# A two-layer hybrid encoder: layer two's first tiles taken through layer one's normalisation, and its first projections begun inside layer one's steps

### What is the reference?

```
# layer A, per stream
u = rms_norm(x, a_norm) @ a_w_in;  xb, gate = split(u)
xc = causal_conv(xb, width 4)
r, i = sigmoid(xc @ wa + ba), sigmoid(xc @ wx + bx)        # 4 blocks of 256
a = exp(8 * r * log_sigmoid(lam)); b = sqrt(1 - a*a) * i * xc
h[t] = a[t] * h[t-1] + b[t]
x1 = x + (h * silu(gate)) @ a_w_out
# shared K and V, then layer B
k, v = split(rms_norm(x1, kv_norm) @ w_kv); k = rms_norm(k, k_norm)
q, g = split(rms_norm(x1, b_norm) @ b_w_in); q = rms_norm(q, q_norm) / 8
o = sink_softmax(q k^T - slope * dist over own and 2 earlier chunks of 64) @ v
y = x1 + (o * silu(g)) @ b_w_out
```

### What was edited?

Tiles 0 to 2 of x1 become a twelfth group of the pipeline: they are loaded into the x buffers, their square sums, roots and norms run at steps 78 to 84, and their transposes go into the second transposed x buffer at steps 86 to 88. For that the x buffers move out of layer one's region, and layer two's buffers are laid out anew over what is free early. The projections of tile 1 are issued on TensorE at steps 90 and 94; the prologue is at 88 (91 on VectorE), and iterations 0 to 2 stand at steps of their own on each engine. The last six half tiles of layer one alternate between two output banks. The output weight arrives in eight pieces, issued from the end of the last scan on. The norms of group 1 are moved to steps 1 to 4, the constants' loads to step 4, the decay tables four steps later, and the third x weight piece is issued before the first transposes have landed.

```diff
@@ -37,23 +37,31 @@
 NX1, NAH = 6, 4
-S_PRO, S_IT = 94, {95: 0, 97: 1, 100: 2}
+IT_SP, IT_PE, IT_ACT, IT_DVE = {92: 0, 93: 1, 97: 2}, {89: 0, 95: 1, 98: 2}, {94: 0, 95: 1, 96: 2}, {94: 0, 96: 1, 98: 2}
+PE_Q1, PE_G1 = 90, 94
+PRO_SP, PRO_ACT, PRO_DVE, PRO_POOL = 88, 88, 91, 88
 
...
 SSQ_AT, ROOT_AT, RECIP_AT, NORM_AT, TURN_AT, XSL_AT = {}, {}, {}, {}, {}, {}
-for _k in range(1, NBLK):
-    _r = {1: 3, 2: 10}.get(_k, 8 * (_k - 1))
+for _k in range(1, NBLK + 1):
+    _r = {1: 1, 2: 9}.get(_k, 8 * (_k - 1))
     ROOT_AT[_r] = _k
-    RECIP_AT[_r + 1] = _k
+    RECIP_AT[_r + (_k > 1)] = _k
     _lite = _k <= FULL0
     for _i in range(3):
-        SSQ_AT[_r - 2 + _i] = 3 * _k + _i
-        NORM_AT[_r + _i + (1 if _lite else 2)] = 3 * _k + _i
-        TURN_AT[_r + _i + (1 if _k < 3 else 2 if _lite else 4)] = 3 * _k + _i
-        if _k + 1 < NBLK:
-            XSL_AT[_r + _i + (1 if _k < 3 else 3)] = 3 * (_k + 1) + _i
+        SSQ_AT[3 * _k + _i] = 1 if _k == 1 else _r - 2 + _i
+        NORM_AT[3 * _k + _i] = _r + _i + (1 if _lite else 2)
+        TURN_AT[3 * _k + _i] = _r + _i + (1 if _k < 3 else 2 if _lite else 4 if _k < NBLK else 6)
+        if _k < NBLK:
+            XSL_AT[3 * (_k + 1) + _i] = _r + _i + (1 if _k < 3 else 3)
 JOB_LOAD = [_s for _s in range(5, 56) if _s % 8 in (5, 7, 1)][:NJOB]
 JOB_MUL = [_s + 3 for _s in JOB_LOAD]
+
+
+def at(table, s):
+    return [q for q in sorted(table) if table[q] == s]
+
+
 PIECE_AT = [_s for _s in range(8, 56) if _s % 8 in (6, 7, 0)][:16]
@@ -115,6 +123,8 @@
     Wkv = sb("Wkv", [128, NCH, 256], BF16)
+    XS = [sb("XS%d" % i, [128, D]) for i in range(3)]
+    XNK = [sb("XNK%d" % i, [128, D], BF16) for i in range(3)]
     e0 = ExitStack()
@@ -152,19 +160,21 @@
     LWORDS = (NTI + NLA + NA2 + NSG) * W + NHG * W // 2 + 2 * D + NCH * D // 2
-    PAD = sb("PAD", [128, LWORDS - (2 * D + D + D + 512 + 4 * D)])
-    X1 = [sb("X1_%d" % i, [128, D]) for i in range(NX1)]
-    SGB = [sb("SGB%d" % i, [128, D]) for i in range(3)]
-    XNB = sb("XNB", [128, D], BF16)
-    X1T = [sb("X1T%d" % i, [128, D], BF16) for i in range(3)]
+    sb("PAD", [128, LWORDS - (2 * D + D + D + 512 + 4 * D)])
     SQ = sb("SQ", [128, D + 128])
     QN = sb("QN", [128, D], BF16)
-    QNT = [sb("QNT%d" % i, [128, D], BF16) for i in range(3)]
     K2 = sb("K2", [128, NAH, 2, 2, 128], BF16); VA = sb("VA", [128, NAH, 2, 65], BF16)
...
     KD = sb("KD", [128, 2, 2, 128], BF16)
+    sb("PADX", [128, 4 * D - (D + 128 + D // 2 + 1024 + 260 + 256 + 65 + 128 + 256 + 256)])
+    X1 = XS + [sb("X1_%d" % i, [128, D]) for i in range(3, NX1)]
+    SGB = [sb("SGB%d" % i, [128, D]) for i in range(3)]
+    QNT = [sb("QNT%d" % i, [128, D], BF16) for i in range(3)]
+    sb("PADQ", [128, NCH * PITCH // 2 - 3 * D // 2])
+    XNB = XNK[0]
+    X1T = [XNK[1], XNK[2], sb("X1T2", [128, D], BF16)]
 
@@ -229,6 +239,9 @@
 
+    def out_bank(w):
+        return PG[1] if w >= 30 and w % 2 else PW
+
     def job(j):
@@ -248,9 +261,13 @@
         def load_xs(q):
-            src, n = (xs[:, :], NS) if sample_tile(q) else (xt[q * 128:(q + 1) * 128, :], 128)
+            src, n = (xs[:, :], NS) if sample_tile(q) else (xt[q * 128:(q + 1) * 128, :] if q < NTILE else None, 128)
             if q >= 3:
                 e.wait_ge(s_nrm, q - 2)
+            if q >= NTILE:
+                v = q - NTILE
+                e.wait_ge(s_x1st[v % 2], 16 * (v // 2 + 1))
+                src = x1d[v * 128:(v + 1) * 128, :]
             e.dma_start(out=XS[q % 3][:n, :], in_=src).then_inc(s_xsl[q % 3], 16)
@@ -295,45 +312,38 @@
         load_xs(5)
-        e.dma_start(out=DISTM[:, :], in_=distm).then_inc(s_dist, 16)
-        e.dma_start(out=GK[:, :], in_=knorm.partition_broadcast(128)).then_inc(s_const, 16)
-        e.dma_start(out=GQ8[:, :], in_=qnorm.partition_broadcast(128)).then_inc(s_const, 16)
-        e.dma_start(out=SINKE[:, :], in_=sinks.partition_broadcast(128)).then_inc(s_const, 16)
-        e.dma_start(out=KM[:, 0:2], in_=kmask[:, 0:2]).then_inc(s_const, 16)
-        e.dma_start(out=KM[:, 2:3], in_=flag.partition_broadcast(128)).then_inc(s_const, 16)
-        e.dma_start(out=sk[0:128 - NS, :], in_=ck[NS:128, :]).then_inc(s_const, 16)
+
+        def load_consts():
+            e.dma_start(out=DISTM[:, :], in_=distm).then_inc(s_dist, 16)
+            e.dma_start(out=GK[:, :], in_=knorm.partition_broadcast(128)).then_inc(s_const, 16)
+            e.dma_start(out=GQ8[:, :], in_=qnorm.partition_broadcast(128)).then_inc(s_const, 16)
+            e.dma_start(out=SINKE[:, :], in_=sinks.partition_broadcast(128)).then_inc(s_const, 16)
+            e.dma_start(out=KM[:, 0:2], in_=kmask[:, 0:2]).then_inc(s_const, 16)
+            e.dma_start(out=KM[:, 2:3], in_=flag.partition_broadcast(128)).then_inc(s_const, 16)
+            e.dma_start(out=sk[0:128 - NS, :], in_=ck[NS:128, :]).then_inc(s_const, 16)
 
...
             elif v == NX1:
-                e.wait_ge(s_xnb, 1)
+                e.wait_ge(s_nrm, NTILE + 1)
             e.dma_start(out=X1[v % NX1][:, :], in_=x1d[v * 128:(v + 1) * 128, :]).then_inc(s_x1l[v % NX1], 16)
...
         def turn_x1(v):
-            if v >= 3:
+            if v < 5:
+                e.wait_ge(s_xnt[v - 2], 16 * (NBLK + 1))
+            else:
                 e.wait_ge(s_kv, v - 2)
-            if v >= 4:
                 e.wait_ge(s_gbb, v - 3)
-            e.wait_ge(s_xnb, v + 1)
+            e.wait_ge(s_xnb, v - 2)
             e.dma_start_transpose(out=v3(X1T[v % 3]), in_=XNB[:, :]).then_inc(s_x1t[v % 3], 16)
...
         def prologue():
-            e.wait_ge(s_gb, GF)
-            e.wait_ge(s_i, NG)
-            e.wait_ge(s_nrm, NTILE)
             e.wait_ge(s_x, NG)
...
             e.dma_start(out=sv[0:128 - NS, :], in_=cv[NS:128, :]).then_inc(s_ckv, 16)
-            load_x1(0)
-            load_x1(1)
-            e.wait_ge(s_kdc, 1)
-            e.dma_start_transpose(out=K2C[:, :, :, :].rearrange("p k r t -> p (k r) t"),
-                                  in_=KD[:, :, :, :].rearrange("p k r t -> p (k r t)")).then_inc(s_k2c, 16)
-            turn_x1(0)
-            turn_x1(1)
 
@@ -342,7 +352,15 @@
                 e.dma_start_transpose(out=v3(OGT), in_=OG[:, :]).then_inc(s_ogt, 16)
-            if f + 2 < NV:
+            if f == 0:
+                e.wait_ge(s_kdc, 1)
+                e.dma_start_transpose(out=K2C[:, :, :, :].rearrange("p k r t -> p (k r) t"),
+                                      in_=KD[:, :, :, :].rearrange("p k r t -> p (k r t)")).then_inc(s_k2c, 16)
+                e.wait_ge(s_gb, GF)
+            if f == 0:
+                for v in range(3, NX1):
+                    load_x1(v)
+            if 4 <= f and f + 2 < NV:
                 load_x1(f + 2)
@@ -362,7 +380,7 @@
                 e.dma_start(out=vd_, in_=VOUT[:n, :]).then_inc(s_kvst, 16)
-            if f + 2 < NV:
+            if 1 <= f and f + 2 < NV:
                 turn_x1(f + 2)
@@ -392,16 +414,17 @@
                     load_xr(m + 2)
-            if s == S_PRO:
+            if s == PRO_SP:
                 prologue()
-            if s in S_IT:
-                iteration(S_IT[s])
-        e.wait_ge(s_cst, 8)
-        e.wait_ge(s_hst, 2)
-        e.dma_start(out=pst, in_=CST[0][:, :, :].rearrange("p c j -> p (c j)")).then_inc(s_cstd, 16)
-        e.dma_start(out=sst, in_=CST[1][:, :, :].rearrange("p c j -> p (c j)")).then_inc(s_cstd, 16)
+            if s in IT_SP:
+                iteration(IT_SP[s])
         for i in range(3, NV + 3):
             iteration(i)
+            if i == 4:
+                e.wait_ge(s_cst, 8)
+                e.wait_ge(s_hst, 2)
+                e.dma_start(out=pst, in_=CST[0][:, :, :].rearrange("p c j -> p (c j)")).then_inc(s_cstd, 16)
+                e.dma_start(out=sst, in_=CST[1][:, :, :].rearrange("p c j -> p (c j)")).then_inc(s_cstd, 16)
         e.wait_ge(s_const, 16 * NCONST)
@@ -417,6 +440,13 @@
         e.transpose(PW[:, 0:120], PVR[:120, :], IDF[:120, :120]).then_inc(s_pset, 1)
+
+        def first_proj(P, c0, done):
+            for half in range(2):
+                for kc in range(NCH):
+                    ins = e.matmul(P[:, half * 512:(half + 1) * 512], XNT[1][:, kc, X0 + 128:X0 + 256],
+                                   WinB[:, kc, c0 + half * 512:c0 + (half + 1) * 512], start=(kc == 0), stop=(kc == NCH - 1))
+            ins.then_inc(done, 1)
 
@@ -456,9 +486,14 @@
 
+            def xcol(kc):
+                if f < 3:
+                    return XNT[1][:, kc, X0 + 128 * f:X0 + 128 * f + 128]
+                return v3(X1T[f % 3])[:, kc, :]
+
             def proj(P, half, c0, done):
                 for kc in range(NCH):
-                    ins = e.matmul(P[:, half * 512:(half + 1) * 512], v3(X1T[f % 3])[:, kc, :],
+                    ins = e.matmul(P[:, half * 512:(half + 1) * 512], xcol(kc),
                                    WinB[:, kc, c0 + half * 512:c0 + (half + 1) * 512], start=(kc == 0), stop=(kc == NCH - 1))
@@ -472,11 +507,12 @@
             if front:
```

(161 more changed lines are left out.)

### Where does the old version spend its time?

The page is one execution under the profiler, slowest core; times in us unless marked ns, Lnnn a source line. Parts: engine busy times, 40 slices in busy tenths (PEclk is TensorE's granted clock), DMA queues, the critical chain, the costliest instruction groups (busy, mean ns, idle before and its releaser), DMA issues.

```text
span 827.7 us, 13699 instructions; the slowest of 8 cores (819.3 to 827.7 us)
## 1 busy us (share of the span) xinstructions
PE 602.9 (73%) x3731; PEld 322.5 (39%) x3781; DVE 614.0 (74%) x1187; ACT 547.2 (66%) x824; POOL 452.2 (55%) x439
## 2 busy tenths in 40 slices
PE   2455655765687999999877148588888888888664
PEld 1222222332243455555444013344554545555332
DVE  4457999999999899999775115348768776887743
ACT  3559869889797879787666314546676667665520
POOL 1326958868787767676666200334445544555451
PEclk9778889689798999999998659879999999999967
DMA  8991747647563353624132444856456456543321
GB/s 172 162 200 39 177 87 183 176 78 177 116 151 80 88 182 95 187 84 123 61 119 78 129 109 111 143 114 105 125 135 115 106 125 132 118 107 86 82 54 42
DMA packets 124371, 98.36 MB, mean 119 GB/s; under 512 B 102672, under 2 KB 104488, under 8 KB 124297
## 3 DMA queue, kind: packets, MB, share of 16 engines
q1 hardware_dynamic: 119225, 88.05, 42.1%
q0 software_dynamic: 5072, 9.44, 7.8%
HBM read 64.28 MB, written 18.19 MB: 100 GB/s over the span
## 4 chain that ended last, share of the span: by engine, by line
issue 22%; DVE 21%; ACT 19%; PE 15%; DMA 13%; POOL 7%; SPq 2%; DVEq 1%; ACTq 0%; POOLq 0%
DVE TI L971 4%; PE PW L568 4%; DMA X<-x1d 3%; DMA WinX<-w_in_a 3%; PE P L461 3%; DVE TI L992 2%; ACT A L765 2%; PE XP L539 2%; DMA QNT<-QN 2%; POOL PTT L1099 2%; DVE SS L907 2%; PE P L468 2%; ACT PE L674 2%; ACT TI L735 2%; ACT LA L758 2%
## 5 line engine op out<-in xcount | busy, mean ns | idle before, releaser
L1099 POOL TENSOR_TENSOR PTT<-PE,EAB 128x1024 bf16<-128x1024 f32 x68 | 145.3, 2139 | 145.9 <-ACT PE L674 145.9
L971 DVE SCALAR_TENSOR_TENSOR TI<-XP,PVT,TI 128x384 f32<-128x384 f32 (+1 forms) x264 | 152.9, 597 | 38.0 <-ACT TI L735 35.6
L539 PE MATMUL XP<-XNT,WinX 128*128 128x387 bf16 (+1 forms) x704 | 150.4, 365 | 29.2 <-DMA XNT<-XNK 14.2
L674 ACT ACTIVATE PE<-PS,MNEG 128x1024 f32<-128x1024 f32 x68 | 75.2, 1106 | 87.0 <-PE PS L441 87.0
L461 PE MATMUL P<-WinB,X1T 128*128 128x512 bf16 x526 | 129.0, 390 | 4.5 <-DVE X L893 3.1
L992 DVE TENSOR_TENSOR_SCAN TI<-LA,HC,TI 128x384 f32<-128x384 f32 (+1 forms) x88 | 102.4, 1164 | 11.5 <-POOL TI L1141 11.3
L539 PEld LDWEIGHTS XP<-XNT,WinX 128*128 128x128 bf16 x704 | 75.1, 108 | 91.5 <-issue 57.8
L1141 POOL TENSOR_TENSOR TI<-A,TI 128x384 f32<-128x384 f32 (+1 forms) x88 | 97.4, 1106 | 22.2 <-ACT A L765 22.0
L583 PE MATMUL GR<-XCb,WG 128*128 128x384 bf16 (+1 forms) x176 | 45.9, 345 | 64.3 <-ACT LA L758 35.7
L1131 POOL TENSOR_TENSOR A<-LA 128x384 f32<-128x384 f32 (+1 forms) x88 | 91.1, 1035 | 0.0
L568 PE MATMUL PW<-WoutA,HG 128*128 128x512 bf16 (+1 forms) x273 | 68.1, 392 | 30.1 <-POOL HG L1124 21.9
(11 more groups left out here) (136 smaller groups left out, 1058.2 us busy)
## 6 DMA issues: line engine op xcount, KB each, us to landing
XS<-xt SPq DMA_DIRECT2D x32, 512.0 KB, 4.1
x1d<-XR SPq DMA_DIRECT2D x18, 512.0 KB, 2.7
X<-x1d SPq DMA_DIRECT2D x18, 512.0 KB, 4.4
XR<-xt SPq DMA_DIRECT2D x17, 512.0 KB, 3.7
BST<-w_in_b SPq DMA_DIRECT2D x16, 512.0 KB, 5.8
yp<-X SPq DMA_DIRECT2D x16, 512.0 KB, 2.9
WinX<-w_in_a POOLq DMA_DIRECT2D x8, 256.0 KB, 15.2
WinG<-w_in_a POOLq DMA_DIRECT2D x8, 256.0 KB, 4.6
```

The lines of the kernel that those rows point to most:

```text
L539: ins = e.matmul(XP[s % NXP][:, 0:n + 3], WinX[:, c, kc, :], XNT[k % 2][:, kc, X0 - 3:X0 + n], start=(kc == 0), stop=(kc == NCH - 1))
L674: e.activation(PX[st % 2][:, :], PS[:, :], AF.Exp, bias=MNEG[:, 0:1])._wait_ge(s_sc, g + 1).then_inc(s_exp, 1)
L971: e.scalar_tensor_tensor(TI[:, s % NTI, 0:n], XP[s % NXP][:, t:t + n], PVT[:, 8 * t + c:8 * t + c + 1], TI[:, s % NTI, 0:n], ALU.mult, ALU ...
L1099: e.tensor_tensor(PTT[st % 2][:, :].rearrange("p (b j q) -> p b j q", b=2, j=4), PX[st % 2][:, :].rearrange("p (b j q) -> p b j q", b=2, j=4),
```

### How fast was the old version?

| | |
|---|---|
| time, median of 3 | 826.61 us (825.34 to 827.16) |
| time of the profiled execution | 828.71 us |
| its span (slowest core) | 827.7 us |
| busy TensorE, VectorE, ScalarE, GpSimd | 602.9, 614.0, 547.2, 452.2 us |
| TensorE busy, 460 to 500 us | 14.33 of 40 us |
| VectorE busy, 460 to 500 us | 7.12 of 40 us |
| TensorE busy, 520 to 540 us | 11.84 of 20 us, DMA share 0.92 |
| TensorE busy, 560 to 580 us | 17.56 of 20 us |

### What happened to the run time?

Faster: a run takes 3.6% less time than it did.

The changed kernel takes 796.86 us (median of 4 runs), against 825.98 us in the same runs for the kernel before: ratio 0.9642 (95% interval 0.9615 to 0.967), 29.1 us less. The forecast was 790 us, range 777 to 804.

A forecast was written before the change was run, and what follows sets the result against it. The prediction took the kernel to be bound, where the change acts, by waits between its two layers, not by any engine. Terms -23 - 7 - 8 + 4 - 5 + 3 = -36 us gave about 790 us, range 777 to 804.

The forecast's parts named there:

- The last scan is held behind layer two's first block, and the block no longer stands in between: Handover between layers, VectorE: without prologue and first block in between, the last group's six projections start some 23 us sooner.
- Overlap of early projections and the second bank, 7 us: Last group's first projection to block 3's first scores: blocks 1 and 2's projections and two output banks save 7 us.
- Output weight in pieces, 8 less 4: Block 3, beside the 2 MB weight load: pieces, issued sooner, save 8 us, less 4 us for transposes meeting them.
- The start, 5 us: Start of layer one: group 1's norms begun at once save up to 8 us, counted as 5 us.
- Three added norms, 3 us: Layer one, VectorE, its fullest engine: the added group's three norms cost about 3 us.

### Why was the prediction right in its range and wrong in three of its terms?

The main cause of the 29.1 us (796.86 us is a median of four runs; the three shorter ones have 796.09, which the differences here go by) is that layer two's first three tiles are made ready ahead of the handover between the layers, which shortens it: from the last convolution tap to the attention of layer two's block 1 the median core took 88.8 us before and 62.6 after. In the trace before, the 25.3 us ahead of layer one's last scan (459.90 to 485.18) go to loading, squaring, norming and transposing layer two's first tiles, one after the other; in the changed kernel the three tiles have gone through layer one's pipeline ahead of that.

The runs show this cause in part. With the block's place on VectorE changed alone and the tiles still late, the kernel took 824.92 us against 826.99: nothing that can be told. With the tiles' norms ten steps later and their transposes eight, and the blocks that use them moved with them, the stretch grew by 10.0 us and the time by 5.8. With one output bank instead of two the time grew by 5.5 us. How the rest of the 26.2 us divides between the early loads, the norms done as a group, the new positions and the root that block 0 no longer shares with tile 2 (VectorE stood idle for 8.09 us at that place before) was not isolated.

- **"The last scan is held behind layer two's first block, and the block no longer stands in between": the size near, the mechanism wrong.** I took 23 us. GpSimd's last gate product came 17.7 us sooner after the last tap, but block 0 still stands ahead of two scans in the changed kernel. And a product freed early was worth little by itself: with block 0 moved behind the scans in the kernel before it came 19.7 us sooner, and 16.8 of these were gone by block 1's attention, because TensorE waited 17.36 us for the transposed tile in its own order. The step took the wait that ended last before one instruction as the only one, where a second in-order queue had the same wait.
- **Overlap of early projections and the second bank, 7 us: the size near, half of the mechanism wrong.** The way from the last product to block 1's attention fell by 8.5 us, nearly all of it between the sums of the last group's six half tiles (28.0 to 19.7 us). The second bank carries 4.6 us of it (801.57 us with one bank). The early projections are a cost: with tile 1's two projections put into its block again, behind layer one's gate projections, the kernel took 5.7 us less (790.39 against 796.09). TensorE was idle there on average, yet a 3.62 us projection stood ahead of the gate projection and half tile on which VectorE and GpSimd then waited.
- **Output weight in pieces, 8 less 4: nearly right.** Block 1 to block 2 fell by 5.6 us; with the whole load back it grew by 4.6 and the time by 2.9, which is hardly clear of the spread of the runs. The transposes that meet the pieces do pay, as forecast: 8.9 to 11.1 us for QN on the eight cores, against 3.3 to 4.7 with no piece under way.
- **The start, 5 us: not in the time.** On the median core group 0 took 12.1 us less and groups 1 and 2 took 6.8 us more, 5.3 us less together, which is the term; on the slowest core it was 10.5 less and 7.8 more. With the old start the kernel took 797.83 us, only 1.7 us more. The forecast had taken 3 us off a gain of 8 for x tiles that load among the weights, and left out what the moved work meets after group 0: VectorE waits at the head of group 1 4.5 to 9.2 us for the load of a later weight, longest on the slowest core, where the old start has no such wait.
- **Three added norms, 3 us: right.** The last x group took 2.7 to 2.8 us more on every core, 38.0 us before and 40.7 after on the median one.

On the median core these stretches add up to 34.4 us less (17.7, 8.5, 5.6 and 5.3, less 2.7), near the 36 of the forecast, though by other mechanisms than it named, so part of the agreement is luck. The time is the slowest core's and fell by 29.1 us. The slowest core ended on average 4.9 us behind the median core before and 6.5 after. What else lies between the 34.4 and the 29.1 us was not isolated.

### What carries over to other kernels?

Between two phases, count the serial chain that feeds the second one's first tiles, and take it out by feeding them through the first phase's pipeline; moving a block in one engine's order only handed the wait to the next in-order engine here. Work put into an engine's idle share can still delay what other engines wait for, so look which of its instructions others wait for, and put the new work behind them. A gain at the start must be checked at the slowest core, some groups later, and against the loads that it now meets.

### What did the runs show of the hardware that was not expected?

Two small transposing DMAs that were issued just behind a 2 MB load from another engine landed only when that load was nearly or just done. In the kernel before, K and QN took 18.2 and 17.6 us from issue to landing, the weight 21.1 us; one block earlier, with no weight under way, they took 4.8 and 4.0. The part on DMA issues of the view on DMA, 519 to 546 us before (KB each, us from issue to landing):

```profile
WoutB<-w_out_b POOLq DMA_DIRECT2D x1, 2048.0 KB, 21.1
K<-KD SPq DMA_TRANSPOSE x1, 18.2
QNT<-QN SPq DMA_TRANSPOSE x1, 17.6
```

And after, with the weight in eight pieces, the same two transposes of the block in which six of the pieces are under way, 496.9 to 499 us (the pieces' time is the median of the two in this window):

```profile
WoutB<-w_out_b POOLq DMA_DIRECT2D x2, 256.0 KB, 8.9
K<-KD SPq DMA_TRANSPOSE x1, 9.7
QNT<-QN SPq DMA_TRANSPOSE x1, 10.7
```

The transposes now take about what a piece takes. Over the eight cores QN's took 15.6 to 17.6 us beside the whole weight and 8.9 to 11.1 beside the pieces. The order of issue showed too: with the whole load put back into the changed kernel, K's transpose, issued 0.1 us ahead of the load, took 6.9 to 8.1 us on the eight cores, and QN's, issued 1.3 us behind it, 17.2 to 18.8. The Trainium skill, DMA: Bandwidth & Descriptors, section Issuing engines are not separate DMA queues, says that loads started by scalar, sync or gpsimd run on the same 16 DMA engines and interleave. The trace agrees that a load from one engine delays transposes from another, with 18.2 and 9.7 us for the same transpose.
